# Token spans of 512, 512 and 128 columns in the first five groups of both down projections

## The diff under test

In the first five groups the spans are tokens 128 to 639, 640 to 1151 and 0 to 127, in that order, in place of 0 to 383, 384 to 767 and 768 to 1151. VectorE's add for a span is one instruction; before, the first span needed two, since it held context and latent tokens. The last group keeps its spans of 384.

```diff
+DOWN_SPANS = ((CTX, 640), (640, T), (0, CTX))
...
-                def down(n, t, c, hH_, hL_, nf):
+                def down(n, t, span, hH_, hL_, nf):
                     if n >= 6:
                         pe.wait_ge(d_x, 144 * z + n - 5)
+                    b, e = span
                     for f in range(nf):
                         at = slice(f * P, (f + 1) * P)
-                        m = three(ps[:, DOWN_BANKS[n % 6], 0:CH], wH[:, down_slot(t), at], wL[:, down_slot(t), at], hH_(f)[:, chunk(c)],
-                                  hL_(f)[:, chunk(c)], f == 0, f == nf - 1)
+                        m = three(ps[:, DOWN_BANKS[n % 6], 0:e - b], wH[:, down_slot(t), at], wL[:, down_slot(t), at], hH_(f)[:, b:e],
+                                  hL_(f)[:, b:e], f == 0, f == nf - 1)
                     m.then_inc(d_ready, 1)
...
                         if g == RARE:
-                            down(s * NC + c, t, c, lambda f: last_at(0, f), lambda f: last_at(1, f), 2)
+                            down(s * NC + c, t, DOWN_SPANS[c], lambda f: last_at(0, f), lambda f: last_at(1, f), 2)
                         else:
-                            down(s * NC + c, t, c, lambda f: hid_at(hH, g, f), lambda f: hid_at(hL, g, f), 4)
+                            down(s * NC + c, t, DOWN_SPANS[c], lambda f: hid_at(hH, g, f), lambda f: hid_at(hL, g, f), 4)
...
-                        down(5 * 24 + c * KT + t, t, chunk_at(zz, c), lambda f: hid_at(hH, LAST, f),
+                        at = chunk(chunk_at(zz, c))
+                        down(5 * 24 + c * KT + t, t, (at.start, at.stop), lambda f: hid_at(hH, LAST, f),
                              lambda f: hid_at(hL, LAST, f), 4)
...
-                def add(n, t, c):
+                def add(n, t, b, parts):
                     dve.wait_ge(d_ready, 144 * z + n + 1)
-                    for cond, b, e in conds(c):
-                        m = dve.scalar_tensor_tensor(x[:, t, b:e], ps[:, DOWN_BANKS[n % 6], b - c * CH:e - c * CH],
-                                                     mod[:, gate + t, cond:cond + 1], x[:, t, b:e],
+                    for cond, lo_t, hi_t in parts:
+                        m = dve.scalar_tensor_tensor(x[:, t, lo_t:hi_t], ps[:, DOWN_BANKS[n % 6], lo_t - b:hi_t - b],
+                                                     mod[:, gate + t, cond:cond + 1], x[:, t, lo_t:hi_t],
                                                      ALU.mult, ALU.add)
                     m.then_inc(d_x, 1)
 
                 def last_add(c, t):
-                    add(5 * 24 + c * KT + t, t, chunk_at(zz, c))
+                    at = chunk_at(zz, c)
+                    add(5 * 24 + c * KT + t, t, at * CH, conds(at))
...
-                        add(n, s % KT, c)
+                        b, e = DOWN_SPANS[c]
+                        add(n, s % KT, b, [(int(b > 0), b, e)])
```

## The program it belongs to

```
h = _rmsnorm(x, ng[0]) * (1.0 + sc1) + sh1
x = x + g1 * 0.5 * _swiglu(h, w_gate[0], w_up[0], w_down[0])
...                                   # attention and RG-LRU, into x
h = _rmsnorm(x, ng[2]) * (1.0 + sc3) + sh3
x = x + g3 * 0.5 * _swiglu(h, w_gate[1], w_up[1], w_down[1])

def _swiglu(h, w_gate, w_up, w_down):
    return (jax.nn.silu(h @ w_gate) * (h @ w_up)) @ w_down
```

## Baseline

| what | value |
|---|---|
| time, median of 3 | 2270.38 us (2267.83 to 2270.4) |
| the profiled execution | span 2266.8 us |
| TensorE matmul busy | 2191.9 us (97%), x13144 |
| TensorE weight load busy | 2105.5 us (93%), x13144 |
| VectorE busy | 1552.2 us (68%) |
| ScalarE busy | 815.4 us (36%) |
| chain that ended last | PE 88%, DVE 7%, ACT 2%, DMA 1% |
| granted TensorE clock, mean | 0.992 |

### Profiler output for the unedited kernel

How to read it: one execution, slowest core, us unless ns; L and a number is a source line. 1 busy time by engine, 2 the same in 40 slices (tenths; PEclk the granted TensorE clock), 3 DMA queues, 4 the chain that set the end, 5 groups by cost and what they waited for, 6 DMA issues and landing times.

```text
span 2266.8 us, 33980 instructions
## 1 busy us (share of the span) xinstructions
PE 2191.9 (97%) x13144; PEld 2105.5 (93%) x13144; DVE 1552.2 (68%) x2607; ACT 815.4 (36%) x1458; POOL 20.1 (1%) x31
## 2 busy tenths in 40 slices
PE   5999999999999999999999999999999999999997
PEld 4989999999999999889977779899999999999996
DVE  6977777778888776666668874686454556756556
ACT  5532222334111144654255662353232323421122
POOL 0000000000000000000000030000000000000000
PEclk9999999999999999999999999999999999999998
DMA  7433333344624304010110011132212123431312
GB/s 290 133 105 135 103 126 111 113 138 131 213 78 158 126 27 151 19 47 28 32 49 22 22 40 38 56 114 68 78 59 86 58 87 101 159 120 52 109 41 84
DMA packets 82292, 210.10 MB, mean 93 GB/s; under 512 B 9856, under 2 KB 36352, under 8 KB 82176
## 3 DMA queue, kind: packets, MB, share of 16 engines
q1 hardware_dynamic: 82176, 208.52, 27.4%
HBM read 172.56 MB, written 35.92 MB: 92 GB/s over the span
## 4 chain that ended last, share of the span: by engine, by line
PE 88%; DVE 7%; ACT 2%; DMA 1%; issue 1%; SPq 0%; DVEq 0%; ACTq 0%
PE ps L717 15%; PE ps L719 15%; PE ps L718 15%; PE ps L792 9%; PE ps L793 9%; PE ps L794 9%; PE ps L972 6%; PE ps L1043 4%; PE ps L1072 2%; PE ps L1058 1%; PE ps L954 1%; DVE sb_nmx L2286 1%; DVE sb_hL L1752 1%; DVE sb_tmp L1761 1%; PE ps L741 1%
## 5 line engine op out<-in xcount | busy, mean ns | idle before, releaser
L717 PE MATMUL ps<-sb_hH,sb_wH 128*128 128x384 f32 x1664 | 562.7, 338 | 10.2 <-DVE sb_hL L1752 4.7
L719 PE MATMUL ps<-sb_hH,sb_wL 128*128 128x384 f32 x1664 | 557.4, 335 | 0.0
L718 PE MATMUL ps<-sb_hL,sb_wH 128*128 128x384 f32 x1664 | 557.3, 335 | 0.0
L717 PEld LDWEIGHTS ps<-sb_hH,sb_wH 128*128 128x128 f32 x1664 | 313.4, 188 | 17.5 <-DVE sb_hL L1752 6.0
L718 PEld LDWEIGHTS ps<-sb_hL,sb_wH 128*128 128x128 f32 x1664 | 313.4, 188 | 1.1
L719 PEld LDWEIGHTS ps<-sb_hH,sb_wL 128*128 128x128 f32 x1664 | 313.4, 188 | 0.0
L2062 DVE SCALAR_TENSOR_TENSOR sb_x<-ps,sb_mod,sb_x 128x384 f32<-128x384 f32 (+2 forms) x384 | 186.2, 513 | 172.6 <-PE ps L719 167.2
L792 PE MATMUL ps<-sb_hH,sb_wH 128*128 128x384 f32 x704 | 236.1, 335 | 4.1 <-DVE sb_tmp L1922 3.9
L793 PE MATMUL ps<-sb_hL,sb_wH 128*128 128x384 f32 x704 | 235.9, 335 | 0.0
L794 PE MATMUL ps<-sb_hH,sb_wL 128*128 128x384 f32 x704 | 235.8, 335 | 0.0
L1226 ACT ACTIVATE sb_wH<-sb_wide 128x512 fp32r<-128x512 f32 x176 | 110.8, 633 | 229.1 <-DVE sb_wide L1806 224.0
(11 more groups left out here) (244 smaller groups left out, 3789.3 us busy)
## 6 DMA issues: line engine op xcount, KB each, us to landing
sb_raw<-in_w_gate SPq DMA_DIRECT2D x56, 512.0 KB, 3.7
sb_raw<-in_w_up SPq DMA_DIRECT2D x56, 512.0 KB, 3.6
sb_raw<-in_w_mod SPq DMA_DIRECT2D x56, 512.0 KB, 3.5
hidden<-sb_tmp SPq DMA_DIRECT2D x132, 192.0 KB, 2.2
sb_hid_raw<-hidden SPq DMA_DIRECT2D x40, 576.0 KB, 6.5
sb_raw<-in_w_dn SPq DMA_DIRECT2D x80, 256.0 KB, 2.7
sb_stage<-in_w_mod SPq DMA_DIRECT2D x4, 2048.0 KB, 15.4
sb_raw<-in_w_in SPq DMA_DIRECT2D x16, 512.0 KB, 3.5
```

Of the source, the lines that this page charges most:

```text
L717: pe.matmul(o, wH, xH, start=begin, stop=False)
L718: pe.matmul(o, wH, xL, start=False, stop=False)
L719: return pe.matmul(o, wL, xH, start=False, stop=end)
```

## Expected

The prediction took TensorE to bound the down projections: streams unchanged, plus 864 short matmuls at 47 ns extra, 41 us, on 2270.4 us gave 2311 us, range 2294 to 2408.

## Measured

Change in run time: +1.8%.

The changed kernel takes 2311.05 us (median of 4, 2309.41 to 2312.62) against 2270.39 us (median of 4): 40.7 us more, ratio 1.018 with a 95% interval of 1.0165 to 1.0194, clear of 1 and under 1.02. The profiled execution spans 2310.6 us against 2266.8 us.

A forecast was written before the change was run, and what follows sets the result against it.

The forecast's parts named there:

- TensorE bounds the stage, and its matmuls are all that counts: Down projections: TensorE busy for all 40 us of both stretches, so a step lasts as long as its matmuls; VectorE's slack changes nothing.
- The column streams sum to the same: Down-projection spans: at 0.42 ns a column plus some 12 ns a matmul, three spans take 520 ns against 521, nothing won.
- A 128-column matmul costs what a load costs: Down projections: each of 864 short matmuls takes about 113 ns in place of 66, adding 41 us on TensorE's path.
- The pace of 110 ns: Weight loads on TensorE: two loads with no matmul between started 110 ns apart, taken as the floor for 128-column matmuls.
- queueing: Rival on weight loads: 110 ns was not their own rate, loads hide behind 128 columns; 2270 us (same: 0.08) or 2265 (faster: 0.03).
- The dearer rivals: 128-column matmuls of the down projections lose more than the 110 ns floor: 2377 or 2408 us, a quarter chance together.
- Loads that each end before the next begins: Rival for the 128-column matmuls: loads 190 ns apart, 864 x 124 ns, 2377 us; shares a quarter chance with the other dearer rival.
- four passes: Rival: 128 columns stream in passes of 53 ns, about 225 ns a matmul, 2408 us; shares a quarter chance with 2377 us.

## Review

### Why the prediction was right, and where its terms were off

The cause of the 40.7 us is the weight load, which 128 columns are too short to cover. Every matmul here loads its own 128 weight columns. A load starts when the matmul before its own starts, and in rows of short matmuls loads follow each other every 111 to 112 ns. A stream of 384 columns takes 174 ns and hides that; one of 128 needs only 60 ns, and TensorE then waits for the next weights. The numbers that show it: 864 matmuls of 128 columns took 107.5 ns each in the mean (median 111.5); with their weights cut to 64 columns they took 60 ns at the median and the kernel 2268.4 us, as the 2268.79 us of the kernel before. That narrowing also halves what a matmul writes, but in the same run the first 512-column matmul behind such a row, with 128 weight columns to load, still waited: 445 ns in its record against 390.

Point by point:

- *TensorE bounds the stage, and its matmuls are all that counts.* It held. TensorE was busy for all 40 us of a stretch of each projection at a granted clock of 1.00, before and after, while VectorE's share fell from 31.8 to 28.7 us and from 26.0 to 20.8 us. VectorE had become cheaper by 4.6 us over the kernel, and no gain from it can be seen: with the weights of the short matmuls cut to 64 columns the ratio to the kernel before was 1.0005 (0.9996 to 1.0015). That run does not price VectorE alone, as its short matmuls took 60 ns where 66 were counted and its long ones 231 ns in the mean where 227 were.
- *The column streams sum to the same, 520 ns for the three spans against 521.* Nearly. The distance between starts was read at 256 and 384 columns and carried on to 512 in a straight line, 227 ns. That was the median; the mean was 231.7 ns. The excess is 1728 x 4.7 ns = 8 us. Some 5 us of it is the first long matmul of each of the 80 steps: in the trace the next start came 291.6 ns after its own in the mean, 65 ns over 227. 72 of them stand right behind a row of short ones and wait for their weights. The rest, some 3 us over all the others, was not explained. At 448 columns too the mean was 3 ns over the line. Carried on to 128 columns, the line gave 66 ns; 57 to 60 were measured where the load was out of the way.
- *A 128-column matmul costs what a load costs, about 113 ns.* The mechanism was right. The mean of 107.5 ns is lower, since the first of each row finds its weights ready. So this term was 5 us too high and that of the long matmuls 8 us too low; 41 us were forecast, 42.7 us are the sum of the distances in the traces, and 40.7 us were timed. The closeness of the total owes something to the two errors having opposite signs.
- *The pace of 110 ns, read from two loads with no matmul in the way.* This one pair carried the sum, and it could have been queueing. It was the load's own rate: rows of 128-column matmuls in the changed kernel (2311.05 us) and of 192-column ones with spans of 448, 512 and 192 (2289.82 us) both ran at 0.11 us a matmul; with spans of 448, 448 and 256 the 256 columns ran at 120 ns, free of the floor (2271.35 us); and half the weight columns brought the pace of 128-column matmuls to 60 ns.
- *The dearer rivals.* Loads that each end before the next begins would be 190 ns apart, and four passes would take some 225 ns. Loads overlapped in the records (0.19 us long, 0.11 us apart), and no 128-column matmul took near 200 ns in a row. More than one pass over 128 columns is out as well: with 64 weight columns such matmuls followed each other every 60 ns, and 192 columns took no longer than 128. The duration of a load's record is not its rate.
- *Arrangement was no cause.* With long and short matmuls in turn the kernel took 2312.4 us. The wait then moved from the short matmul's successor in a row of short ones to the long matmul behind each short one, whose record grew from 390 to 443 ns. A later long stream cannot pay for a short one ahead of it.

The Trainium skill, "TensorE: Matmul & The Clock Gate", section "LDWEIGHTS (loading the stationary operand)", states that a load takes its number of weight columns divided by 1.2 in ns, whatever the number of rows: 107 ns for 128 columns. The trace agrees within some 5 ns, with 111 to 112 ns from one load to the next in rows of short matmuls. For 64 columns it gives 53 ns; starts were 60 ns apart there, which may as well be the stream's own time as the load's. The same page, "Step-by-step: what each phase is for", says that the next weights load while the present matmul runs. Here the load for a matmul starts within 0.01 us of the start of the matmul before it (a matmul at 623.85, the next one's load at 623.86), and with long and short matmuls in turn no load came earlier than that, so one load ahead and no more.

### What to carry to other kernels

Where every matmul has its own weights, a matmul costs the larger of its stream and of one load, here 0.42 ns a column plus 6 to 15 ns against 111 ns for 128 weight columns. Cutting a token range into 512 + 512 + rest wins nothing in itself over equal parts, since the overhead goes by matmuls and not by their length, and it loses as soon as the rest streams for less than a load, at these rates between 192 and 256 columns (192 took 111 ns in a row, 256 took 120). Look for the load's rate at a place in the trace where one load follows another and no long stream sets their distance; the duration in its record (188 to 192 ns) is not what it costs in a row.

### What the runs showed of the hardware that was not expected

- A wait for weights stands inside the matmul's record, not ahead of it. The page of the profile shows TensorE busy for 97% in both kernels and no idle time; the wait is seen only as a longer record: 276 ns against 222 at 128 columns, 443 against 390 at 512.
- The fixed cost beside the stream was not the same for all lengths: with 0.42 ns a column, as read from 256 and 384 columns, it was 6 ns at 128 columns (60 measured, with 64 weight columns), 12 to 13 at 256 (120) and 384 (174), 12 at the median of 512 (227), and 15 in the mean of 448 (203.3). Why long matmuls in these spans ran up to some 10 ns over their median in part of the rows stays open (about a tenth of those of 512 columns took 236 ns or more).
